# A pair's lower and upper block products moved between the second and third tile step of the next pair

### Which function is being tuned?

```python
r, k, v, wd, ad, gd = split(centred_conv3(zb, shift))        # zb: columns of x @ w_in
w_raw = w0 + einsum('bldr,drc->dblc', tanh(wd), w2)          # "rw"
decay = exp(-exp(-softplus(-w_raw) - 0.5))
a     = sigmoid(a0 + einsum('bldr,drc->dblc', ad, a2))       # "ra"
kk    = k * k_k;  kk = kk * rsqrt(max(sum(kk * kk), 1e-12))  # "nm", "nb"
k_dir = k * (1 + (a - 1) * k_a)
# scan, per head and direction, with a = -kk and b = kk * a:
s = s * w_t + (s @ a_t) b_t^T + v_t k_t^T ;  y_t = s @ r_t
```

### Which lines change?

In the feature loop, two steps of the next pair's tiles come first. Then, for j of 1 to 4, the lower and upper blocks of pair j - 1 are made, where they stood at the end of the previous turn. Then comes one more step, and only then the wait for the bias parts and the rates "rw". The blocks of pair 4 stay where they were, behind the loop. Nothing is added or left out; only TensorE's order changes.

```diff
                 nxt = tiles((BTILE + 2 * j + 2, BTILE + 2 * j + 3))
+                advance(nxt, 2)
+                if j:
+                    lower_blocks(j - 1, 0, 3)
+                    upper_blocks(j - 1)
+                advance(nxt, 1)
                 pe.wait_ge(F["bias"], j + 1)
-                advance(nxt, 1)
                 rates("rw", j, TW, 0)
-                advance(nxt, 3)
+                advance(nxt, 2)
                 rates("ra", j, TA, 1)
                 advance(nxt, 3)
                 pe.wait_ge(F["squares"], j + 1)
                 norms(j)
                 advance(nxt, 2)
                 norms_spread(j)
                 advance(nxt, 1)
                 bonus_and_gate(j)
                 finish(nxt)
-                lower_blocks(j, 0, 3)
-                upper_blocks(j)
+            lower_blocks(BPAIRS - 2, 0, 3)
+            upper_blocks(BPAIRS - 2)
```

### Where does the old version spend its time?

One profiled execution on the slowest core, in us unless ns is written; L12 is line 12 of the kernel. 1 busy time (PEld: TensorE's weight loads), 2 busy tenths in 40 slices (PEclk: granted clock), 3 DMA queues, 4 the chain that ended last, 5 costly groups with the idle time before them and its releaser, 6 DMA issues.

```text
span 1476.9 us, 25418 instructions; the slowest of 8 cores (1460.7 to 1476.9 us)
## 1 busy us (share of the span) xinstructions
PE 1223.2 (83%) x10946; PEld 851.7 (58%) x10946; DVE 589.6 (40%) x1044; ACT 292.5 (20%) x540; POOL 365.5 (25%) x436
## 2 busy tenths in 40 slices
PE   3678699999989999999896778799977987776765
PEld 0245389899758998888775666576542332221211
DVE  0222286655356456788678433444332000000002
ACT  0112201111350143323334133133110000000000
POOL 1000044343005202967859458000000000000000
PEclk9978999999988999999997898799987999999998
DMA  9998789877773114450636777889999999999996
GB/s 287 314 311 269 237 272 287 238 205 194 202 238 92 58 49 133 131 164 21 197 108 184 228 208 267 256 284 295 333 334 340 338 336 339 339 341 338 339 338 236
DMA packets 103814, 357.51 MB, mean 242 GB/s; under 512 B 42680, under 2 KB 46288, under 8 KB 75544
## 3 DMA queue, kind: packets, MB, share of 16 engines
q1 hardware_dynamic: 87528, 296.95, 62.1%
q10 hardware_dynamic: 16176, 58.95, 12.9%
HBM read 333.80 MB, written 22.05 MB: 241 GB/s over the span
## 4 chain that ended last, share of the span: by engine, by line
PE 41%; DMA 32%; POOL 15%; SPq 5%; DVE 3%; issue 3%; ACT 1%; ACTq 0%; POOLq 0%; DVEq 0%
DMA buf<-w_up 9%; DMA buf<-w_down 9%; PE bank L1306 7%; POOL buf L888 7%; DMA buf<-ada 7%; POOL buf L887 7%; PE bank L916 7%; PE bank L917 7%; PE bank L918 7%; DMA buf<-diagonal_blocks 2%; PE bank L1144 2%; SPq L736 2%; DMA turned_inverse_blocks<-buf 2%; PE bank L1023 1%; DMA buf<-wrg 1%
## 5 line engine op out<-in xcount | busy, mean ns | idle before, releaser
L1306 PE MATMUL bank<-buf 128*64 128x512 f32 x1152 | 278.3, 613 | 86.5 <-DMA buf<-w_up 43.1
L916 PE MATMUL bank<-buf 128*128 128x330 f32 (+1 forms) x832 | 296.1, 356 | 8.0 <-DVE buf L1967 3.2
L917 PE MATMUL bank<-buf 128*128 128x330 f32 (+1 forms) x832 | 290.1, 349 | 0.0
L918 PE MATMUL bank<-buf 128*128 128x330 f32 (+1 forms) x832 | 289.4, 348 | 0.0
L1306 PEld LDWEIGHTS bank<-buf 128*64 128x64 f32 x1152 | 77.0, 138 | 263.3 <-issue 109.2
L916 PEld LDWEIGHTS bank<-buf 128*128 128x128 f32 x832 | 161.0, 194 | 30.6 <-issue 11.7
L918 PEld LDWEIGHTS bank<-buf 128*128 128x128 f32 x832 | 161.0, 193 | 9.2
L917 PEld LDWEIGHTS bank<-buf 128*128 128x128 f32 x832 | 161.6, 194 | 7.6
L865 POOL CAST buf<-buf 128x1024 fp32r<-128x1024 f32 x30 | 36.5, 1217 | 373.5 <-DMA buf<-wst 373.5
L888 POOL TENSOR_TENSOR buf<-buf 68x30 f32<-68x30 f32 (+9 forms) x180 | 118.5, 659 | 14.1
L887 POOL TENSOR_TENSOR buf<-buf 68x30 f32<-68x30 f32 (+9 forms) x180 | 116.3, 646 | 14.1
(11 more groups left out here) (249 smaller groups left out, 1364.7 us busy)
## 6 DMA issues: line engine op xcount, KB each, us to landing
buf<-w_up SPq DMA_DIRECT2D x64, 1024.0 KB, 32.7
buf<-w_down SPq DMA_DIRECT2D x64, 1024.0 KB, 32.7
buf<-ada SPq DMA_DIRECT2D x32, 1024.0 KB, 11.0
buf<-adaquarters SPq DMA_DIRECT2D x32, 1024.0 KB, 17.6
buf<-adarows ACTq DMA_DIRECT2D x60, 512.0 KB, 6.7
buf<-wst SPq DMA_DIRECT2D x52, 512.0 KB, 6.0
buf<-w_out SPq DMA_DIRECT2D x16, 1024.0 KB, 23.3
buf<-wvu SPq DMA_DIRECT2D x16, 512.0 KB, 7.1
```

The source lines that it names most:

```text
L916: pe.matmul(dst, wh[slot][:, c], high, start=k == 0, stop=False)
L917: pe.matmul(dst, wh[slot][:, c], rest, start=False, stop=False)
L918: mm = pe.matmul(dst, wl[slot][:, c], high, start=False, stop=k == KT - 1)
L1306: mm = pe.matmul(dst[hs, :], lhs, piece[:, columns(b, h)], start=first, stop=last_one)
```

### What were the times without the change?

| | |
|---|---|
| times, three runs | 1484.42, 1484.6, 1479.13 us; median 1484.42 us |
| profiled execution | 1479.01 us; span of its slowest core (core 5) 1476.9 us |
| spans of the 8 cores | 1460.7 to 1476.9 us |
| granted TensorE clock, means of the cores | 0.938 to 0.949 |
| busy, share of the span | PE 83%, DVE 40%, ACT 20%, POOL 25% |
| chain that ended last | PE 41%, DMA 32%, POOL 15%, SyncE's queue 5%, DVE 3% |
| 600 to 650 us, busy in 50 us | PE 49.06, DVE 42.04, POOL 35.24, ACT 17.48 |
| HBM, mean over the span | 241 GB/s; 333 to 341 GB/s from 1034 to 1440 us |

### What was predicted before the run?

The prediction took GpSimd's chain of triangular solves to set the feature stage's end. It summed 4.5 - 1 - 0.5 = +3 us, 0.2%, from 1484.4 to about 1487 us, between 1479 and 1494 us in 8 cases of 10.

### Faster or slower?

The kernel needs nearly the same time, 0.47% more.

| | before | after |
|---|---|---|
| median of 19 runs | 1481.75 us | 1487.66 us |
| profiled execution | 1479.01 us | 1487.66 us |
| spans of the 8 cores | 1460.7 to 1476.9 us | 1464.9 to 1485.5 us |
| busy, PE / DVE / POOL, slowest core | 1223.2 / 589.6 / 365.5 us | 1218.5 / 591.4 / 362.9 us |

The ratio is 1.0047, 95% interval 1.0027 to 1.0067: slower by about 7 us (0.0047 x 1481.75), with bounds of 4 and 10 us. The ratio compares only executions in which the cores of neither die were slowed by a lower clock, so it is not quite the quotient of the two medians. The profiled core (core 5 in both) was busy for nearly as long as before on every engine (PE 4.7 us less, VectorE 1.8 us more), so the loss is waiting.

A forecast was written before the change was run, and what follows sets the result against it.

The forecast's parts named there:

- the root: Feature stage: pair 0's blocks feed GpSimd's chain of six triangular solves, so delaying pair 0's costs in full.
- the first term: Two tile steps ahead of pair 0's blocks start its solve and the chain behind it about 4.5 us later.
- the bias wait: TensorE's four waits for the bias parts, 3.2 us in all, are saved but lie off the chain.
- the wait for the norms: TensorE's 2.0 us wait should grow by about 2 us a pair, as VectorE begins the next pair 4.5 us later; off the chain.
- the blocks of pairs 1 to 4 are there long before GpSimd wants them. Delaying those costs nothing.: Feature stage: SyncE waits 77.6 us in all for solves, up to 34.3 us at a time, so delaying these blocks is free.
- what is given back: Of the 4.5 us delay, solves give back about 1 us and the weight stream 0.5 us, leaving +3 us.
- 1 us from shorter solves: GpSimd's solves may give back about 1 us, as they overlap less with VectorE's feature work.
- 0.5 us in the weight stream: The weight stream that bounds the last third may absorb another part of the delay, 0.5 us in the sum.
- The rival that was named: If TensorE's stage sets the scan stage, 3 us of bias waits come back, about 1481 us; no chance of its own given.

### Why was the prediction right in its place and half its size?

**The main cause.** The change makes pair 0's lower blocks two tile steps later. Their inverses, the first of six triangular solves on GpSimd, come later, and so does everything that stands behind a solve in SyncE's issue queue. What cost the time in the change is, as far as the runs go, one such thing: the weight transfers (pieces) for TensorE's fifth turn stand behind the second solve, the first landed 6.3 us late, and TensorE stood still for them. The kernel took 1.0047 of the time before (interval 1.0027 to 1.0067, 7 us). With pair 0's blocks alone put back it took 0.9993 (0.9956 to 1.0029), and with nothing changed but the gather of pair 0's blocks held by 10.4 us it took 1.0087 (1.0034 to 1.0140). With the solves on time and the pieces alone 5.7 us late it took 1.0037 (1.0008 to 1.0067).

**Right: the root and the first term.** The prediction took pair 0's two tile steps (4.5 us) as the delay of all six solves. The gather of pair 0's blocks started 4.3 us later, median of eight cores. The six solves ended 6.5, 5.5, 4.4, 4.9, 7.0 and 5.7 us later. The first four follow from pair 0. The fifth started 7.1 us late, 2.2 us more than the fourth ended: ahead of the fourth solve's scatter SyncE's queue has loads that wait for the first scan products, and these follow TensorE's last tile matmul, which was 9.3 us late.

**Not contradicted, not isolated: the bias wait was worth nothing.** The prediction named TensorE's wait for the bias parts (3.2 us) as off the chain. The waits vanished. With pair 0's blocks put back and the other moves kept, the kernel took the time of before, but TensorE's wait for the norms had grown by 5.0 us there, so a gain could have been hidden.

**Right in direction, somewhat small: the wait for the norms.** The prediction said that TensorE's wait for the norms, 2.0 us, would grow by about 2 us a pair, off the chain. On the profiled core it went from 2.0 to 14.4 us up to 830 us, about 3 us for each of the four turns that are reordered. It grew to 7.0 us in the kernel with pair 0's blocks put back too, which lost nothing that could be measured.

**Incomplete: "the blocks of pairs 1 to 4 are there long before GpSimd wants them. Delaying those costs nothing."** With the solves on time this held for the blocks that the change moves: the kernel in which only those of pairs 1 to 3 and the bias wait were moved took 0.9993 (0.9956 to 1.0029). The step looked at GpSimd alone, and at the sum of SyncE's waits for a solve (77.6 us), in which the fourth wait was only 1.9 us. It had no term for the other things that wait behind a solve. TensorE does the blocks of pair 3 in order with the tile steps that the change puts ahead of them, and the weights for these steps are issued behind a solve. The first of those pieces landed 6.3 us late, TensorE stood still for 6.2 to 10.6 us on the eight cores, pair 3's gather started 14.0 us late, and the last tile matmul ended 9.3 us late. With those pieces issued ahead of the wait for the solve, in the changed kernel, the last tile matmul ended 0.5 us earlier than before the change and the time was 1.0019 (0.9976 to 1.0062), an interval too wide to tell how much of the loss came back. With solves on time and only the pieces 5.7 us late, it was 1.0037 (1.0008 to 1.0067).

**Wrong: what is given back.** The sum was 4.5 us less 1 us from shorter solves less 0.5 us in the weight stream, +3 us. The first four solves took 54.9, 52.0, 50.3 and 48.3 us, medians of the cores, where they had taken 53.3, 52.4, 52.3 and 44.9 us: 205.5 us in place of 202.9 us; the last two took 37.1 us in both. So nothing came back in the solves. Between the third's end and the fourth's start 2.4 us did (4.4 us late, then 2.0), and the fourth lost more than that again. The third did get 2.0 us shorter, with VectorE busy for 74% of it in place of 78%, but the fourth got 3.4 us longer, with VectorE busy for 85% in place of 81%. The 4.3 us were 6.5 us by the first solve's end: 0.7 us more until it started and 1.6 us in it. No run shows the 0.5 us of the weight stream by itself. The measured 7 us has an interval of 4 to 10 us: it excludes the 3 us of the sum, but not the 4.5 us that went in.

**Luck:** the absolute time of 1487 us lay beside the measured 1487.66 us partly because two misses met. The loss was 7 us and not 3, and the median of before, over 19 runs, was 1481.75 us and not 1484.42 us.

**The rival that was named** (TensorE's stage, not GpSimd's, sets the scan stage, and so the bias waits come back as a gain) had half the matter: after the change TensorE's stage did set the start of the scan stage, but as a loss.

**Also shown:** late solves cost by themselves. With the gather of pair 0's blocks held 10.4 us and the weight pieces issued early, so that the last tile matmul was on time, the kernel took 1.0070 (1.0051 to 1.0090) against 0.9984 (0.9966 to 1.0002) with the pieces early alone. There TensorE waited 18.2 us for pair 0's scaled keys (6.7 us with the pieces early alone), whose load SyncE issues behind the third solve.

**Open:** how the 7 us divide between the late piece and the moved blocks of pair 3 behind it. With the old order of blocks a piece 12.5 us late made the last tile matmul 12.4 us late; in the change 6.3 us made 9.3.

### What carries over to other kernels?

When a chain runs through one engine, list everything that waits in the same issue queue behind it, not only its own consumers: here weights and keys for TensorE stood behind a solve of GpSimd and carried its delay to it. Before work is placed behind another step, look at when the inputs of that step land in each turn. In this kernel the first link of the serial chain had no slack, though the later ones had up to 34.3 us.

### What did the runs show of the hardware?

**TensorE's clock after a stall.** Stretches of 8 us of the kernel after: busy time of PE, its weight loads, DVE, ACT and POOL with their instructions in brackets, then the granted clock, the DMA share and GB/s. TensorE stood still from 709.2 to 719.8 us:

```profile
700.00:708.00 8.00, 8.00 (x46) 7.49 (x45) 4.75 (x14) 0.00 (x0) 3.61 (x2) 1.00 0.28 72
708.00:716.00 8.00, 1.23 (x7) 0.81 (x5) 0.00 (x0) 0.00 (x0) 0.00 (x0) 0.89 0.71 173
716.00:724.00 8.00, 4.17 (x13) 3.88 (x14) 2.71 (x2) 2.87 (x4) 6.84 (x15) 0.50 0.87 336
724.00:732.00 8.00, 8.00 (x140) 7.43 (x139) 4.40 (x9) 0.00 (x0) 7.14 (x12) 0.97 0.40 158
```

The clock fell from full (2.4 GHz) to half (1.2 GHz) in the stall, and the first matmuls after it took 0.61 us where the same form took 0.31 us before it. So the wait is a little dearer here than its length. The Trainium skill's page "TensorE: Matmul & The Clock Gate", section "Part 1: The HAM clock gate", says that an idle array is returned to 1.2 GHz and that activity releases it; this trace agrees.

**GpSimd beside VectorE.** One solve is the same sequence of GpSimd instructions each time. In the kernel before it took 53.3 us in the first turn, with VectorE busy for 84% of it, and 37.1 us as the sixth, with VectorE busy for 35% (medians of the cores, each share over the solve's own time). The runs also move VectorE's work under one and the same solve. The fourth took 40.7 us with VectorE busy for 56% of it (gather held, pieces ahead), 44.9 us at 81% (before) and 48.3 us at 85% (the change). The third took 47.2 us at 57% (only the pieces held) and 52.3 us at 78% (before). The Trainium skill's page "GPSIMD Engine Reference", section "1. Specifications", says that GpSimd's interfaces to SBUF are shared with VectorE, with contention for VectorE's instructions with two SBUF inputs. The durations agree with that. They do not show which instructions of VectorE are the cause, and the share is not the whole of it: the fifth solve took 37.0 or 37.1 us in every run, at 31 to 38%.
